# Chunk states of a retention layer from split keys and values, with the conv taps spread over eight chunks

### What does this kernel compute?

```python
# rotary keys, values, then in chunks of 128 tokens
zeta = jnp.exp(log_gamma[:, None] * (c - 1 - idx)[None])
chunk_kv = jnp.einsum('bhnkd,bhnke->bhnde', k * zeta[None, :, None, :, None], v)
...
y_ret = retention_group(p_q, p_k, p_v, p_g, positions, ...)      # forward and backward scan
u = proj_a * jax.nn.sigmoid(proj_b)                               # 31 taps per channel follow
y_conv = conformer_conv_group(p_a, p_b, conv_w[l], conv_b[l], ...)
x = x + jnp.concatenate([y_ret, y_conv], axis=-1) @ w_out[l]
x = x + memory_cross_attention(rmsnorm(x, ...), rmsnorm(mem, ...), w_xq[l], w_xkv[l], w_xo[l])
hm = rmsnorm(x, mlp_norm_w[l])
x = x + jnp.square(jax.nn.relu(hm @ w_ff1[l])) @ w_ff2[l]
return rmsnorm(x, final_norm_w)
```

### What does the change do?

The keys and the weighted values of every chunk but the last are rounded by ScalarE into `k_hi` and `v_hi`; GpSimd subtracts these from the originals into `k_lo` and `v_lo`. The state of such a chunk is then three rounded products per head, accumulated, in place of one fp32 product. The four new tiles have one buffer each. VectorE does 16 taps per chunk instead of 18, so the taps end in the eighth chunk, and what follows them moves one chunk back.

```diff
+        k_hi, k_lo, v_hi, v_lo = (alloc(n, [P, R], F32R) for n in ("k_hi", "k_lo", "v_hi", "v_lo"))
...
-        CONV_TAPS_UNTIL = 6
+        CONV_TAPS_UNTIL = 7
...
                 if r + 2 < RC:
                     chunk_low(r + 2)
+                if r < RC - 1:
+                    for n, (low, high, full) in enumerate(((k_lo, k_hi, k_rot[r % 2]), (v_lo, v_hi, v_w[r % 2]))):
+                        pool.wait_ge(kv_hi, 2 * r + n + 1)
+                        pool.tensor_tensor(low[:, :], full, high[:, :], ALU.subtract).then_inc(kv_lo, 1)
...
+                if r < RC - 1:
+                    pe.wait_ge(kv_lo, 2 * r + 2)
                 for h in range(HEADS):
                     cut = slice(HD * h, HD * (h + 1))
-                    ins = pe.matmul(ps[:, bank, cut], k_rot[r % 2][:, cut], v_w[r % 2][:, cut], start=True, stop=True)
+                    if r == RC - 1:
+                        ins = pe.matmul(ps[:, bank, cut], k_rot[r % 2][:, cut], v_w[r % 2][:, cut], start=True, stop=True)
+                        continue
+                    pe.matmul(ps[:, bank, cut], k_hi[:, cut], v_hi[:, cut], start=True, stop=False)
+                    pe.matmul(ps[:, bank, cut], k_hi[:, cut], v_lo[:, cut], start=False, stop=False)
+                    ins = pe.matmul(ps[:, bank, cut], k_lo[:, cut], v_hi[:, cut], start=False, stop=True)
                 ins.then_inc(kvp_mm, 1)
...
                 chunk_squares(r + 2)
+                if r < RC - 1:
+                    if r:
+                        act.wait_ge(kvp_mm, r)
+                    act.wait_ge(rope_out, r + 5)
+                    act.activation(k_hi[:, :], k_rot[r % 2], ACT.Copy).then_inc(kv_hi, 1)
+                    act.wait_ge(v_ev, r + 3)
+                    act.activation(v_hi[:, :], v_w[r % 2], ACT.Copy).then_inc(kv_hi, 1)
...
-                more = min(CT * TAPS, taps_done + 18)
+                more = min(CT * TAPS, taps_done + 16)
```

More of the change, by code:

```diff
@@ L248, in build @@
         kv_mm, kvp_mm, s_upd, wt_ch = sem("kv_mm"), sem("kvp_mm"), sem("s_upd"), sem("wt_ch")
+        kv_hi, kv_lo = sem("kv_hi"), sem("kv_lo")
         qk_mm, qk_ev, xi, q_dec = sem("qk_mm"), sem("qk_ev"), sem("xi"), sem("q_dec")
```

### Where does the old version spend its time?

The page is one execution under the profiler, slowest core; times in us unless marked ns, Lnnn a source line. Parts: engine busy times, 40 slices in busy tenths (PEclk is TensorE's granted clock), DMA queues, the critical chain, the costliest instruction groups (busy, mean ns, idle before and its releaser), DMA issues.

```text
span 587.1 us, 8179 instructions; the slowest of 8 cores (584.1 to 587.1 us)
## 1 busy us (share of the span) xinstructions
PE 574.8 (98%) x3296; PEld 501.6 (85%) x3296; DVE 410.9 (70%) x611; ACT 266.0 (45%) x409; POOL 221.8 (38%) x120
## 2 busy tenths in 40 slices
PE   6999999999999999999999999999999999999995
PEld 5789888888888888889988998889988988989974
DVE  5947937999999722764964876546695695695673
ACT  5695762311111312555261965444556165174253
POOL 4400044433222524229673023310562471562553
PEclk9899999999999999999999999999999999999999
DMA  8996411212223232387276544445666566666501
GB/s 232 314 324 202 140 36 73 73 72 73 71 77 137 75 143 73 115 242 253 73 226 220 164 148 140 143 144 164 185 187 184 183 193 190 184 184 186 172 1 71
DMA packets 25572, 89.02 MB, mean 152 GB/s; under 512 B 2848, under 2 KB 4128, under 8 KB 25408
## 3 DMA queue, kind: packets, MB, share of 16 engines
q1 hardware_dynamic: 25536, 88.51, 48.4%
HBM read 87.45 MB, written 1.05 MB: 151 GB/s over the span
## 4 chain that ended last, share of the span: by engine, by line
PE 95%; DVE 2%; DMA 1%; issue 0%; POOL 0%; POOLq 0%; SPq 0%; DVEq 0%
PE ps L463 18%; PE ps L580 18%; PE ps L470 9%; PE ps L582 9%; PE ps L853 5%; PE ps L859 5%; PE ps L852 5%; PE ps L483 4%; PE ps L489 4%; PE ps L484 4%; PE ps L549 3%; PE ps L599 2%; PE ps L796 2%; PE ps L553 1%; DMA table<-in_table 1%; PE ps L621 1%
## 5 line engine op out<-in xcount | busy, mean ns | idle before, releaser
L427 POOL TENSOR_TENSOR wraw_r<-wraw,whi 128x1024 fp32r<-128x1024 f32 x48 | 127.2, 2669 | 163.1 <-ACT whi L896 163.1
L1167 DVE SCALAR_TENSOR_TENSOR wraw_r<-wraw,table,whi 128x512 fp32r<-128x512 f32 (+1 forms) x112 | 123.9, 1169 | 6.6 <-ACT whi L896 6.3
L580 PE MATMUL ps<-whi,chunk_reg_r 128*128 128x512 f32 x448 | 124.2, 399 | 0.0
L580 PEld LDWEIGHTS ps<-whi,chunk_reg_r 128*128 128x128 f32 x448 | 83.3, 188 | 19.6
L896 ACT ACTIVATE whi<-wraw,table 128x512 fp32r<-128x512 f32 (+1 forms) x112 | 78.2, 775 | 5.3 <-DMA wraw<-in_tiles 5.3
L582 PE MATMUL ps<-wraw_r,chunk_reg_r 128*128 128x512 f32 x224 | 70.4, 395 | 0.0
L896 ACT ACTIVATE whi<-wraw 128x1024 fp32r<-128x1024 f32 x64 | 65.2, 1055 | 6.8 <-DMA wraw<-in_tiles 6.8
L955 ACT ACTIVATE chunk_reg_r<-chunk_reg 128x1024 fp32r<-128x1024 f32 x14 | 14.8, 1057 | 106.2 <-DMA chunk_reg<-in_xt_rest 106.2
L853 PE MATMUL ps<-rope_reg_r,whi 128*128 128x256 f32 x256 | 62.1, 281 | 0.0
L852 PE MATMUL ps<-rope_reg_r,whi 128*128 128x256 f32 x256 | 62.0, 281 | 0.0
L381 POOL TENSOR_TENSOR rope_reg<-rope_reg 128x512 f32<-128x512 f32 x16 | 20.7, 1295 | 102.9 <-DVE rope_reg L1291 102.9
(11 more groups left out here) (255 smaller groups left out, 1066.3 us busy)
## 6 DMA issues: line engine op xcount, KB each, us to landing
wraw<-in_tiles SPq DMA_DIRECT2D x128, 512.0 KB, 4.5
chunk_reg<-in_xt_rest SPq DMA_DIRECT2D x14, 512.0 KB, 3.7
rope_reg<-in_x_rest SPq DMA_DIRECT2D x14, 512.0 KB, 4.5
own_reg<-in_xt_halo SPq DMA_DIRECT2D x8, 144.0 KB, 8.7
res<-in_x_own SPq DMA_DIRECT2D x2, 512.0 KB, 16.0
own_reg<-in_mem_t SPq DMA_DIRECT2D x1, 1024.0 KB, 8.4
rope_reg<-in_mem SPq DMA_DIRECT2D x2, 512.0 KB, 3.6
rope_reg<-in_fin_w SPq DMA_DIRECT2D x1, 512.0 KB, 5.7
```

Source lines behind the costliest of these rows:

```text
L427: pool.tensor_tensor(wlo[:, s, :], wraw[:, s, :], whi[:, s, :], ALU.subtract).then_inc(w_lo_pool, 1)
L580: mm(ps[:, pair + c, :], x, whi[:, s, 512 * c:512 * c + 512], start=(k == 0 and opening), stop=False)
L1167: dve.scalar_tensor_tensor(out=wlo[:, s, cut], in0=wraw[:, s, cut], scalar=cols[:, c:c + 1], in1=whi[:, s, cut], op0=ALU.mult, op1=ALU.sub ...
```

### What were the times without the change?

| what | value |
|---|---|
| time, median of three runs (lowest to highest) | 586.87 us (586.83 to 587.16) |
| the profiled execution: its time; span of the slowest core | 588.91 us; 587.1 us |
| TensorE busy, share of the span | 574.8 us, 98% |
| VectorE, ScalarE, GpSimd busy | 410.9 us, 266.0 us, 221.8 us |
| chain that ended last | TensorE 95%, VectorE 2%, DMA 1% |
| L599, chunk state, TensorE | 112 records, 14.7 us busy |
| L1324, a tap on VectorE, 128x256 | 120 times, 563 ns each |
| L381, sum of the rotation on GpSimd, 128x512 | 1295 ns each |
| granted TensorE clock, mean of the cores | 0.995 to 0.998 |

### What happened to the run time?

Run time went up by 2.5%.

The changed kernel takes 601.58 us (601.29 to 602.33, four runs), the kernel before 586.98 us beside it: ratio 1.0247, 95% interval 1.0234 to 1.0259, or 14.6 us slower. The forecast was 593.8 us in a range up to 600.

A forecast was written before the change was run, and what follows sets the result against it. TensorE was taken to bound the kernel, busy for 98% of the span. To 586.9 us the forecast added 6.2 us for longer states and 1.2 us for the first wait, less some overlap: 593.8 us, range 586.5 to 600.

The forecast's parts named there:

- Direction and the products: Thirteen chunk states on TensorE: twelve rounded products each, 0.48 us more per state, 6.2 us in all; slower at 0.80.
- The first wait: First chunk: GpSimd finishes the low parts at 111.6 us, TensorE wants the state at 110.4; about 1.2 us, once.
- The splits run on ScalarE and GpSimd, which have room in most chunks: Chunk loop: rounding and subtractions fit beside other work; only the first chunk was charged a wait, about 1.2 us.
- Later chunks leave about half a microsecond or more: Chunks after the first: low parts ready with about half a microsecond or more to spare, so no wait.
- is not itself on the path: Chunk loop: VectorE was taken not to set the kernel's time; no cost was put on it.
- 2 x 0.56 us: VectorE in each chunk: two convolution taps fewer were said to free this much time.
- the rotation to come early: VectorE in each chunk: the time freed by two taps fewer, 2 x 0.56 us, keeps the rotated keys early.
- products at half the price of a 256-column one: Chunk states: weight loads hide, 2.3 us saved against 1.2 us of waiting, near 585.7 us; faster was given 0.12.
- products at four passes: Chunk states: a rounded product costs four passes of 128 columns, 0.22 us, giving about 610 us; no separate chance.

### Why was the prediction wrong?

**Direction and the products: right.** The forecast was slower because twelve rounded products replace eight fp32 records per state, each at a floor of about 0.114 us that was put down to the load of its weights, 6.2 us in all. The products start 0.112 us apart, TensorE's chunk grew from 12.09 to 12.52 us, and with the subtractions left out the kernel takes 593.2 us, 5.7 us over the kernel before. No run varied the weights, so that their load sets the 0.112 us stays an inference from starts that hardly follow the streamed columns (0.117 us with 16 of them, 0.118 us with 256). The Trainium skill, page "TensorE: Matmul & The Clock Gate", section "LDWEIGHTS (loading the stationary operand)", puts a weight load at the number of weight columns over 1.2, in ns, which makes an estimate of 107 ns for 128 columns; the 0.112 us agree within 5%.

**The first wait: right in kind.** Forecast 1.2 us for the first chunk's low parts, measured 1.44 us; GpSimd's two subtractions took 1.47 and 1.45 us, where 1.3 us had been taken for each. What the forecast left out is that the wait can cost more than its length: on five of the eight cores the granted clock fell after it, and the second state came 15.98 to 16.03 us after the first, against 14.33 to 14.34 us on the others.

**The step that failed:** "The splits run on ScalarE and GpSimd, which have room in most chunks", and with it "Later chunks leave about half a microsecond or more", for which no working was given, and VectorE "is not itself on the path". GpSimd had the room, but its work is not free for VectorE. While a GpSimd subtraction runs, a convolution tap, which reads two operands from SBUF, does not finish: it takes 1.51 us beside a subtraction of 1.48 us, against a median of 0.47. Two subtractions per chunk raise sixteen taps from 8.57 to 10.27 us. VectorE's chunk then takes 14.02 us where TensorE's takes 12.52, although it has two taps fewer. The prediction put this cost at nothing, and it credited the two taps with 2 x 0.56 us, where taking them out alone shortened VectorE's chunk by 0.42 us (12.73 to 12.31). It took the rotation to come early; it came later in each chunk, until TensorE waited.

The trace of the kernel before had the sign. VectorE's chunk of 12.73 us was already longer than TensorE's 12.09 us, and the longest taps lasted 2.6 us against a median of 0.48; the tap that starts at 156.40 us, beside GpSimd's token subtraction, takes 2.25 us:

```profile
155.97 2.40 POOL L377 TENSOR_TENSOR chunk_reg_r<-chunk_reg,chunk_reg_r 128x1024 fp32r<-128x1024 f32 x1
```

```profile
L1324 DVE SCALAR_TENSOR_TENSOR acc_reg<-own_reg,table,acc_reg x120: 469/476/2617, 106.7 to 189.6; 128x256 f32<-128x256 f32 x120
```

**The main cause of what was missed** is therefore GpSimd's subtractions slowing VectorE. With the subtractions made and the products left plain, where no product waits for a low part, the kernel is still 8.6 us slower (596.1 us), and TensorE goes from state to state in 13.97 us, VectorE's own pace of 13.98. With the products changed and the subtractions left out, it is 5.7 us slower. Together that is 14.3 of the 14.6 us measured, though the two need not simply add. With the subtractions moved to VectorE its chunk falls from 14.02 to 13.21 us and TensorE's wait from 6.1 to 2.0 us; the device time, 598.6 us, falls by 3.0 us, the median core's span by 4.8 us.

The chunk loop shows the same on all eight cores of each profile. From the first state to the thirteenth the kernel before needs 149.4 us on every core and the changed one 160.9 to 162.0 us. With the subtractions left out it is 154.7 us on every core, with plain products 156.7 to 158.0 us, and with the subtractions on VectorE 156.1 to 157.7 us.

**Where the 14.6 us lie in one trace.** The first state waits 1.44 us. From the first state to the thirteenth the traced core needs 161.95 us, 12.5 us more than before: 12 x 0.43 = 5.2 us of longer states; four waits of 0.71, 1.54, 1.22 and 1.23 us, 4.7 us; about 0.2 us of restart after each, 0.9 us; and one chunk of 14.16 us without a wait, 1.6 us over the 12.52 us of such a chunk, in which TensorE's granted clock fell. The thirteenth state itself adds 0.43 us, so 14.4 us are found. The spans of the two traced cores differ by only 12.4 us, because the core of the kernel before had waited 4.6 us for weights in its first 30 us, against 2.1 us on the core of the changed kernel, and was ready for its first state 2.0 us later.

**The rivals of the prediction:** products at half the price of a 256-column one did not come (0.112, not 0.059 us), nor products at four passes (0.22 us).

**What stays open:** why, with the subtractions on VectorE, the slowest core lies 1.8 to 3.3 us above the median one. On that core of the profiled execution 1.6 us of it is the lower clock after the first wait; the other executions have no trace.

### What carries over to other kernels?

Before work goes to GpSimd because it is idle, look at what VectorE does in the same stretch: here a tap with both inputs in SBUF was held up for as long as GpSimd's instruction ran. The two subtractions cost VectorE 1.70 us per chunk that way, more than doing them itself (0.68 us each; a chunk of 13.21 us in place of 14.02). Compare VectorE's time per round with that of the bounding engine, with that cost in it; here 12.7 against 12.1 us left no room. A mean duration hides this: the taps' mean of 563 ns mixed taps of 0.47 us with about one per chunk that was held up. And replacing one fp32 product by three rounded ones costs half as much again at 128 columns: three records 0.112 us apart in place of two 0.111 us apart.

### What did the runs show of the hardware that was not expected?

Taps beside GpSimd stand still, and VectorE operations with one operand in PSUM do not: 0.68 us for the operation at 117.91 us while GpSimd was subtracting, as elsewhere. GpSimd lost a little too: its 128x512 subtractions took 1.47 us beside the taps and 1.29 us once the taps were done.

A wait of TensorE can cost more than its length. Windows of the changed kernel (window; length; TensorE's busy time and count, granted clock, DMA share, GB/s), around the wait of 1.23 us that ended at 206.66 us, and the one of 1.54 us that ended at 178.68 us:

```profile
205.00:207.50 2.50, 1.27 (x10) 1.00 0.34 79
207.50:210.00 2.50, 2.50 (x13) 0.74 0.84 341
210.00:212.50 2.50, 2.50 (x8) 0.58 0.00 0
212.50:220.00 7.50, 7.50 (x34) 1.00 0.00 0
```

```profile
176.00:178.68 2.68, 1.14 (x5) 1.00 0.20 34
178.68:183.00 4.32, 4.32 (x25) 1.00 0.56 222
```

The granted clock went toward its lower level of 1.2 GHz after one wait and stayed at 2.4 GHz after another that was longer. The fall cost 1.6 us in that chunk (14.16 us against 12.52). Every core of that execution had one such fall in the loop, after different waits: on cores 1, 3, 4, 6 and 7 after the first wait (clock 0.89 between 108 and 124 us), on cores 0 and 2 after 206 us (0.88 between 206 and 220 us), on core 5 between 175 and 189 us (0.88). With the subtractions left out no core waits between 100 and 290 us, and the clock is 1.00 there on all eight. What decides after which wait the clock falls, the runs do not show.
